# Attention steps issued in twos, a fourth exponential buffer and shorter filling pieces in a transformer layer kernel

**Profiler page.** One profiled execution on the slowest core, in us unless ns is written; L12 is line 12 of the kernel. 1 busy time (PEld: TensorE's weight loads), 2 busy tenths in 40 slices (PEclk: granted clock), 3 DMA queues, 4 the chain that ended last, 5 costly groups with the idle time before them and its releaser, 6 DMA issues.

```text
span 2124.5 us, 45606 instructions; the slowest of 8 cores (2107.0 to 2124.5 us)
## 1 busy us (share of the span) xinstructions
PE 2006.8 (94%) x16910; PEld 1108.5 (52%) x16910; DVE 1009.0 (47%) x1889; ACT 1178.5 (55%) x2250; POOL 212.0 (10%) x295
## 2 busy tenths in 40 slices
PE   3899999998999999998888899999999999999997
PEld 1566666665566656665454444444444444444444
DVE  2566666665556656566554433334242433332322
ACT  2677777768888888887788332323232323232322
POOL 2222332221011111100101000000000000000000
PEclk9999999999999999999999999999999999999999
DMA  8532333325364565541819725050405041323211
GB/s 295 152 103 100 112 107 108 101 91 98 88 112 92 109 119 101 100 82 61 171 58 187 140 51 124 16 120 7 118 20 119 21 102 38 85 55 85 50 43 41
DMA packets 138740, 200.70 MB, mean 94 GB/s; under 512 B 76896, under 2 KB 97696, under 8 KB 137632
## 3 DMA queue, kind: packets, MB, share of 16 engines
q1 hardware_dynamic: 97680, 162.13, 26.1%
q0 software_dynamic: 40848, 35.66, 12.3%
HBM read 164.39 MB, written 60.49 MB: 106 GB/s over the span
## 4 chain that ended last, share of the span: by engine, by line
PE 85%; DMA 6%; DVE 3%; ACT 2%; issue 2%; SPq 1%; POOL 0%; DVEq 0%; ACTq 0%; POOLq 0%
PE ps L976 21%; PE ps L963 21%; PE ps L772 10%; PE ps L950 10%; PE ps L994 6%; PE ps L763 6%; PE ps L865 5%; DMA s_wst<-win 2%; ACT s_PT L1023 1%; DMA x1s<-s_xre 1%; PE ps L899 1%; PE ps L999 1%; PE ps L744 1%; PE ps L876 1%; DVE s_accS L1481 1%
## 5 line engine op out<-in xcount | busy, mean ns | idle before, releaser
L1023 ACT ACTIVATE s_PT<-ps,s_k_btab 128x1024 bf16<-128x1024 f32 (+1 forms) x544 | 567.8, 1087 | 105.1 <-PE ps L994 85.7
L963 PE MATMUL ps<-s_fT,s_Wup 128*128 128x512 bf16 (+1 forms) x2304 | 456.5, 360 | 10.2 <-DVE s_accS L1481 6.2
L976 PE MATMUL ps<-s_Wdn,s_upT 128*128 128x512 bf16 (+1 forms) x2112 | 457.9, 379 | 0.0
L950 PE MATMUL ps<-s_KV,s_PT 128*128 128x130 bf16 x4224 | 338.2, 223 | 19.2 <-DVE s_accS L1481 18.0
L963 PEld LDWEIGHTS ps<-s_fT,s_Wup 128*128 128x128 bf16 x2304 | 210.0, 99 | 253.9 <-issue 14.1
L976 PEld LDWEIGHTS ps<-s_Wdn,s_upT 128*128 128x128 bf16 (+1 forms) x2112 | 207.5, 98 | 248.7 <-issue 0.7
L1178 ACT ACTIVATE s_rst<-ps 128x512 f32<-128x512 f32 (+1 forms) x288 | 159.2, 556 | 285.6 <-PE ps L963 281.9
L950 PEld LDWEIGHTS ps<-s_KV,s_PT 128*128 128x128 bf16 x4224 | 249.6, 98 | 122.6 <-issue 117.2
L1541 DVE TENSOR_TENSOR s_upT<-s_rst 128x512 bf16<-128x512 f32 (+1 forms) x288 | 183.5, 640 | 251.1 <-ACT s_rst L1178 249.7
L772 PE MATMUL ps<-s_Win,s_hT 128*128 128x512 bf16 (+1 forms) x1056 | 250.5, 386 | 18.3 <-POOL s_Win L1592 15.0
L994 PE MATMUL ps<-s_qT,s_KV 64*128 64x256 bf16 (+1 forms) x2176 | 211.8, 273 | 13.0 <-ACT s_PT L1023 10.3
(11 more groups left out here) (168 smaller groups left out, 1790.4 us busy)
## 6 DMA issues: line engine op xcount, KB each, us to landing
s_xin<-xp SPq DMA_DIRECT2D x32, 512.0 KB, 3.7
s_x1r<-x1s SPq DMA_DIRECT2D x32, 512.0 KB, 6.6
s_xres<-x1s SPq DMA_DIRECT2D x32, 512.0 KB, 6.5
yp<-s_yf SPq DMA_DIRECT2D x32, 512.0 KB, 3.7
s_wst<-win SPq DMA_DIRECT2D x5, 2048.0 KB, 27.8
s_xre<-xp SPq DMA_DIRECT2D x19, 512.0 KB, 3.7
x1s<-s_xre SPq DMA_DIRECT2D x19, 512.0 KB, 3.3
kp<-s_kf SPq DMA_DIRECT2D x32, 256.0 KB, 3.5
```

Source lines behind the costliest of these rows:

```text
L950: ins = pe.matmul(bank[6 + qt][:, s * VW:(s + 1) * VW], lhsT=pt[:, s, q0:q0 + 128], rhs=Vat(h, 2 * m + t), start=m == 0 and t == 0 and s == 0,
L963: ins = pe.matmul(bank[b][:, 0:ntk], lhsT=Wup[:, kc, c_ * 128:(c_ + 1) * 128], rhs=fT[gp % 2][:, kc, 0:ntk], start=kc == 0, stop=kc == 7, ...
L976: ins = pe.matmul(bank[b][0:nt, :], lhsT=upT[:, c_, kk * 128:kk * 128 + nt], rhs=Wdn[c_ // 8][:, c_ % 8, n * 512:(n + 1) * 512], start=c_ ...
L1023: act.activation(out=PT[n % NPT][:, :, 0:w], in_=ps[:, 2 + 2 * sl:4 + 2 * sl, 0:w], func=AF.Exp, bias=C["btab"][:, bi:bi + 1])._wait_ge(S[ ...
```

**Timings so far.**

| | before |
|---|---|
| median of 3 runs (lowest, highest) | 2131.44 us (2125.17, 2133.6) |
| the profiled execution: its time; span of its slowest core | 2126.0 us; 2124.5 us |
| span of the fastest core | 2107.0 us |
| busy TensorE, ScalarE, VectorE, over the span | 94%, 55%, 47% |
| from 500 to 1000 us: busy TensorE, ScalarE | 479.2 us, 431.1 us |
| from 1000 to 1140 us: busy TensorE, ScalarE | 121.9 us, 112.8 us |
| first and last exponential of attention | 467.5 us, 1187.1 us |
| granted TensorE clock, from 500 to 1140 us, by stretches | 0.95 to 1.00 |

**Reference program.**

```python
def diff_attend(q, k, v, q_pos, k_pos, lam, slopes):
    s1 = jnp.einsum('bqhd,bkhd->bhqk', q[..., :DIFF_DH], k[..., :DIFF_DH]) * scale
    s2 = jnp.einsum('bqhd,bkhd->bhqk', q[..., DIFF_DH:], k[..., DIFF_DH:]) * scale
    mask = (k_pos[None, :] // CHUNK) <= (q_pos[:, None] // CHUNK)
    dist = jnp.abs(q_pos[:, None] - k_pos[None, :]).astype(jnp.float32)
    bias = jnp.where(mask[None], -slopes[:, None, None] * dist[None], -jnp.inf)
    p = jax.nn.softmax(s1 + bias, axis=-1) - lam * jax.nn.softmax(s2 + bias, axis=-1)
    return jnp.einsum('bhqk,bkhv->bqhv', p, v)
...
o = jnp.concatenate([o_g, o_d], axis=-1)
x = x + rms(o @ w_out, g_post_mix)
f = jnp.square(jax.nn.relu(rms(x, g_pre_ffn) @ w_ff_up)) @ w_ff_down
x = x + rms(f, g_post_ffn)
```

**Patch.** Steps go in twos: scores of steps n+2 and n+3 (`ATT` n and n+1), values of n, filling, values of n+1, filling. Where the second step of a pair begins a head, all filling of the pair stands between the two values blocks. A fourth exponential buffer is placed over `rst1`, and the MLP's first norms use other scratch and wait for it. Filling work is cut into pieces of half the size (one W_out matmul of 512 columns, four transposes), the target is 0.35 us per step less 0.2 at a diagonal one, and no more than 0.7 us, less 0.2 per diagonal step, goes into a pair. Events of ScalarE and VectorE that belong to the filling work are moved between the two `ATT` events or behind them. On even diagonal steps the distance matmuls come ahead of the score matmuls.

```diff
@@ -22,7 +23,7 @@
 QG = 256
 NG = NT // 2
 VW = 130
-NPT = 3
+NPT = 4
 ACOL = 2 * VW
 ISQ_D = 1.0 / 32.0
 ISQ_H = 128.0 ** -0.5
@@ -121,9 +122,9 @@
     return steps
 
 
-SUBS = {"W1": 4, "W2": 4, "SP": 2}
-COST = {"KV": 0.45, "U": 0.45, "F": 0.25, "O": 0.7, "W0": 0.5, "W1": 0.435, "W2": 0.435, "SK1": 0.45, "SK2": 0.45,
-        "SS": 0.5, "SP": 0.45, "SSN": 0.5, "SPN": 0.25, "UP": 1.73, "DN": 6.9}
+SUBS = {"W0": 2, "W1": 8, "W2": 8, "SK1": 2, "SK2": 2, "SS": 2, "SP": 4}
+COST = {"KV": 0.45, "U": 0.45, "F": 0.25, "O": 0.7, "W0": 0.25, "W1": 0.218, "W2": 0.218, "SK1": 0.23, "SK2": 0.23,
+        "SS": 0.22, "SP": 0.22, "SSN": 0.5, "SPN": 0.25, "UP": 1.73, "DN": 6.9}
 
 
 def expand(events):
@@ -152,7 +153,9 @@
 
 
 EP_AFTER = [("EPB", 2), ("EPC", 3), ("EPD", 6), ("EPE", 8)]
-GAP_FILL = 0.45
+GAP_FILL = 0.1
+PAIR_FILL = 0.7
+DIAGONAL = 0.2
 
 
 def front_events():
@@ -248,7 +251,7 @@
     return out
 
 
-FILL = 0.32
+FILL = 0.35
 
 UNITS = [1, 1, 2, 1, 2, 1, 2, 2, 2, 2, 1]
 
@@ -307,42 +310,53 @@
     done = 0.0
     hold = 0
     cur = []
-    if True:
-        for i, n in enumerate(range(len(steps))):
-            gi, h, m, g = steps[n]
-            if h == 0 and m == 0:
-                if gi + 1 < NG:
-                    tl.append(("QL", gi + 1, 0, True, 0.0))
-                if gi >= 1:
-                    tl += [("GL", o, 0, True, 0.0) for o in TILES[2 * gi - 2:2 * gi]]
-
-            def value(n=n, m=m, g=g, hd=gi * 4 + h):
-
-                nonlocal late
+    stats = []
+    sums = []
+    due = []
+    base = list(itertools.accumulate(FILL - DIAGONAL * (s_[2] == s_[3]) for s_ in steps))
+    base = [v - 8 * FILL for v in base]
+    for n, (gi, h, m, g) in enumerate(steps):
+        hd = gi * 4 + h
+        if h == 0 and m == 0:
+            if gi + 1 < NG:
+                tl.append(("QL", gi + 1, 0, True, 0.0))
+            if gi >= 1:
+                tl += [("GL", o, 0, True, 0.0) for o in TILES[2 * gi - 2:2 * gi]]
+
+        if n % 2 == 0:
+            tl.append(("ATT", n, 0, True, 0.0))
+            tl += stats
+            tl.append(("ATT", n + 1, 0, True, 0.0))
+            tl += due
+            due = sums
+            sums = []
+            stats = []
+
+        between = n % 2 == 1 and m == 0
+        for part in range(2):
+            if part == (1 if between else 0):
                 tl.append(("PV", n, 0, True, 0.0))
-                if m < g:
-                    return
-
-                old = [d for d in late if d[0][1] <= hd // 2 - 2]
-                tl.extend((d[0][0], d[0][1], 0, True, 0.0) for d in sorted(old, key=lambda d: d[1]))
-                late = [d for d in late if d[0][1] > hd // 2 - 2]
-                tl.append(("EPA", hd, 0, True, 0.0))
-                if hd % 2 == 1:
-                    late += [[(e, hd // 2), w] for e, w in EP_AFTER]
-
-            tl.append(("ATT", n, 0, True, 0.0))
-
-            gap = m == 0 and n > 0
-            if not gap:
-                value()
+                if m == g:
+                    old = [d for d in late if d[0][1] <= hd // 2 - 2]
+                    tl.extend((d[0][0], d[0][1], 0, True, 0.0) for d in sorted(old, key=lambda d: d[1]))
+                    late = [d for d in late if d[0][1] > hd // 2 - 2]
+                    tl.append(("EPA", hd, 0, True, 0.0))
+                    if hd % 2 == 1:
+                        late += [[(e, hd // 2), w] for e, w in EP_AFTER]
+                continue
             for d in late:
                 d[1] -= 1
             for d in [d for d in late if d[1] <= 0]:
                 tl.append((d[0][0], d[0][1], 0, True, 0.0))
             late = [d for d in late if d[1] > 0]
             tl.extend(timed.get(n, []))
-            target = FILL * (n - 8) + (GAP_FILL if gap else 0.0)
-            while done < target - 1e-6 and n >= hold:
+            if n % 2 == 0:
+                spent = 0.0
+                room = PAIR_FILL - DIAGONAL * ((m == g) + (steps[n + 1][2] == steps[n + 1][3]))
+                if n + 1 < len(steps) and steps[n + 1][2] == 0:
+                    continue
+            target = base[n] + (GAP_FILL if between else 0.0)
+            while done < target - 1e-6 and n >= hold and spent < room:
                 if not cur:
                     if back and back[0][0] <= n:
                         cur = back.pop(0)[1]
@@ -351,8 +365,21 @@
                         break
                 ev = cur.pop(0)
                 done += ev[4]
+                spent += ev[4]
+                if ev[0] in ("WB", "SX", "SXN"):
+                    stats.append(ev)
+                    if ev[0] == "SXN":
+                        hold = n + 3
+                    continue
+                if ev[0] == "WC" and "WB" in [e[0] for e in stats]:
+                    sums.append(ev)
+                    continue
+                if ev[0] in ("SP", "SPN") and "SX" in [e[0][0:2] for e in stats]:
+                    tl += stats
+                    stats = []
+                assert not (ev[0] == "W1" and ev[3] and (sums or due))
                 tl.append(ev)
-                if ev[0] == "W0":
+                if ev[0] == "W0" and ev[3]:
 
                     hold = n + 2
                 if ev[0] == "SR":
@@ -362,8 +389,7 @@
                         at_step(n + 6 + 7 * j, ("WU", j))
                     at_step(n + 62, ("WU", 12))
                     at_step(n + 69, ("WU", 13))
-            if gap:
-                value()
+    tl += stats + due + sums
     assert max(timed) < len(steps)
     tl += cur
     for _, w in back:
@@ -566,7 +592,7 @@
     Eg = at("Eg", [128, 512], F32)
     a_end = cur[0]
     cur[0] = b0
-    PT = [at("PT%d" % i, [128, 2, 512]) for i in range(NPT)]
+    PT = [at("PT%d" % i, [128, 2, 512]) for i in range(3)]
     fxo_at = cur[0]
     qT = [at("qT%d" % i, [128, 2, 4, 128]) for i in range(2)]
     accS = at("accS", [128, 8, 2, VW], F32)
@@ -607,6 +633,7 @@
     x1r = at("x1r", [128, 1024], F32)
     oc0 = at("oc0", [64, 1024], where=cur[0])
     rst = [at("rst%d" % i, [128, 512], F32) for i in range(2)]
+    PT.append(at("PT3", [128, 2, 512], where=cur[0] - 2048))
 
     kv0 = max(cur[0], a_end)
     cur[0] = kv0
@@ -678,7 +705,7 @@
     for n, s_ in enumerate(steps):
         group_first.setdefault(s_[0], n)
         group_last[s_[0]] = n
-    ord_W0 = [e[1] for e in tl if e[0] == "W0"]
+    ord_W0 = [e[1] for e in tl if e[0] == "W0" and e[3]]
     posW = {o: i for i, o in enumerate(ord_W0)}
 
     def ntok(o):
@@ -845,15 +872,16 @@
                 full(ins, b)
             elif kind == "W0":
                 nt = ntok(o)
-                if o == 0:
+                if k == 0 and o == 0:
                     pe.wait_ge(S["sfs"], 8)
                     pe.wait_ge(S["glz"], 16)
-                else:
+                elif k == 0:
                     pe.wait_ge(S["eoc"], 2 * (place[(o - 1) // 2] + 1))
                     pe.wait_ge(S["gl%d" % slot[o]], 16 * (nth[o] + 1))
-                for kc in range(8):
+                for kc in range(4 * k, 4 * k + 4):
                     ins = pe.transpose(bkb[b][:, kc, 0:nt], ocs(o)[0:nt, kc * 128:(kc + 1) * 128], ident[0:nt, 0:nt])
-                full(ins, b)
+                if last:
+                    full(ins, b)
             elif kind in ("W1", "W2"):
                 nt = ntok(o)
                 n = 0 if kind == "W1" else 1
@@ -861,41 +889,42 @@
                     if posW[o] == 0:
                         pe.wait_ge(S["wout"], 16)
                     freed(pe, ("W0", o))
-                for kc in range(2 * k, 2 * k + 2):
-                    ins = pe.matmul(bank[b][0:nt, :], lhsT=oT[:, kc, 0:nt], rhs=Wout[:, kc, n * 512:(n + 1) * 512],
-                                    start=kc == 0, stop=kc == 7, skip_group_check=True)
+                ins = pe.matmul(bank[b][0:nt, :], lhsT=oT[:, k, 0:nt], rhs=Wout[:, k, n * 512:(n + 1) * 512],
+                                start=k == 0, stop=last, skip_group_check=True)
                 if last:
                     full(ins, b)
             elif kind in ("SK1", "SK2"):
                 m = o
-                if kind == "SK1":
+                if kind == "SK1" and k == 0:
                     pe.wait_ge(S["ks%d" % (m % 2)], 16 * (m // 2 + 1))
                 k0 = 0 if kind == "SK1" else 2
-                for kk in range(2):
-                    for h in range(4):
-                        ins = pe.transpose(bkb[b][:, kk * 4 + h, :], ksb[m % 2][:, k0 + kk, h * 128:(h + 1) * 128], ident[:, :])
-                full(ins, b)
+                for h in range(4):
+                    ins = pe.transpose(bkb[b][:, k * 4 + h, :], ksb[m % 2][:, k0 + k, h * 128:(h + 1) * 128], ident[:, :])
+                if last:
+                    full(ins, b)
             elif kind == "SS":
                 m = o
-                freed(pe, ("SK1", m))
-                freed(pe, ("SK2", m))
-                if m == 0:
-                    freed(pe, ("KV", 0))
-                    freed(pe, ("Q2", 0))
```

(47 more changed lines are left out.)

**Outcome.** New time over old: 1.0035, so close to no change.

The changed kernel took 2133.6 us (median of 20 runs) against 2129.9 us for the kernel before on the same chips: ratio 1.0035, 95% interval 1.0019 to 1.0051. It is slower by 0.35%, some 7 us, where 48 us less were forecast.

The account below looks back on a forecast made before the run. The prediction took TensorE to set the attention stage's pace, with ScalarE close behind. Its terms, 52 + 10 - 14 = 48 us off, gave 2084 us, 8 in 10 between 2060 and 2112.

Parts of the forecast that it names:

- Fewer changes of matmul kind: TensorE in the attention stage: score steps in twos save 0.19 us per pair, over 272 pairs 52 us.
- The loop between the engines: TensorE and ScalarE through two score slots: they stall each other perhaps 0.05 us a pair, 14 us lost.
- The way to the slower side: Attention stage: coupled pairs leave ScalarE waiting 0.3 us each for scores, 82 us against 62 gained, 2151 us; slower 0.04.
- ScalarE's idle time as 85.7 us: Attention stage: ScalarE sat idle 85.7 us waiting for scores, TensorE only 10.3 us waiting for exponentials.
- floor of 640 us for the stage: Attention stage: ScalarE's other work, some 50 us, leaves a floor near 640 us, against 672 forecast.
- The rest of the change: Attention stage: ceiling, lighter diagonal pairs and distance matmuls first on even steps remove bunches behind ScalarE's waits, about 10 us.
- The fourth buffer: Exponential buffers in the attention stage: the fourth only keeps the loop through two score slots from tightening; no size given.

**Why the prediction was wrong.**

The forecast was 48 us less; measured were 7 us more. The main cause: issuing the scores of two steps together does save TensorE time, but with only two score slots it makes TensorE and ScalarE wait for each other. TensorE's waits for exponentials went from 9.8 to 41.8 us in the 710 us looked at, and ScalarE's for scores from 99.6 to 117.6 us. The second cause is the thinned filling (matmuls of W_out and of the running streams) at the start of each head, which bared the copy of the value accumulator by VectorE: TensorE's waits for it went from 18.0 to 27.2 us.

What each part did, by kernels with a part left out or put back (ratio to the kernel before on the same chip; mean span of the eight cores, for which the kernel before has 2114 to 2115 us):

| kernel | ratio, 95% interval | mean core span |
|---|---|---|
| pairs alone | 1.0146 (1.0106 to 1.0186) | 2146.8 us |
| the whole change with three exponential buffers | 1.0099 (1.0076 to 1.0122) | 2136.6 us |
| the whole change | 1.0035 (1.0019 to 1.0051) | 2125.9 us |
| the whole change without the pairs | 1.0064 (1.0039 to 1.0088) | 2131.8 us |
| the whole change, filling put back at heads' starts | no interval | 2117.8 us (2 runs) |

**Fewer changes of matmul kind: right in kind, too large in sum.** The claim was 0.19 us per pair, 52 us in all. Eight score matmuls together take 0.54 us instead of 2 x 0.33, values followed by filling 0.46 us instead of 0.56 followed by scores, 0.2 us per pair in undisturbed stretches. The Trainium skill, TensorEngine Tiling (Array Packing), section Key Properties, says that changing the tiling mode drains the engine; by that rule the trace agrees, with about 0.1 us per change. Only 22 us arrived as busy time in the 710 us (82.1 to 79.3 ns per matmul). The product 0.19 x 272 took every pair as undisturbed. On core 7 the second four scores waited for their slot in 96 of 271 pairs; there the scores take 0.72 us besides the wait, and next to nothing is saved. An estimate from these figures, 175 x 0.2 and 96 x 0.04 us, is 39 us at full clock; the lower clock below takes up to 12 us of it on this core.

**The loop between the engines: the step that failed.** The prediction priced the waits through the two score slots at 0.05 us a pair, 14 us in all, from average work in steady flow. Measured were 32 us on TensorE's side, and the torn pairs took part of the 52 us as well. By the forecast the pairs were to gain 52 less 14, 38 us; measured, they gained 6 us added to the rest of the change, and alone they cost 31 us. The second scores of a pair now need an exponential that was not needed so early before, and the next scores come only after two value blocks and all filling. So either engine has less reserve against the other, and an uneven step can become a wait on one side and then on the other: in one stretch 0.5 us of small norm operations on ScalarE came before a wait of 0.63 us on TensorE, in another a load that landed late. With exponentials shortened by 0.2 us in full steps the changed kernel gained 22 us and the kernel before only 6, so about 16 us of the loss (7 to 26 by the intervals) hang on ScalarE's length alone. The way to the slower side that the prediction named was this one, at 82 us of waiting on ScalarE; its waits for scores rose by 18 us. The prediction also read ScalarE's idle time as 85.7 us; another 15.3 us ended with distance matmuls. Its floor of 640 us for the stage is not the sum of the 568 us of exponentials and some 50 us of other work that it names, which is 618 us; no term of its sum rests on that.

**The rest of the change: its sign depends on the pairs.** The ceiling, the lighter diagonal pairs and the distance matmuls put first were to gain 10 us. With all of the change but the pairs the kernel took 2137.3 us, 14 us more than before, and the waits for the accumulator's copy went from 18 to 42 us. Beside the pairs it is the other way: from pairs alone to the change with three buffers the mean core span falls by 10 us. The two intervals overlap a little, so this gain is less sure than the loss. What costs in either case is the filling at the heads' starts. By the order of the program, TensorE's work between a head's last values and the next head's first (scores and filling, estimated from the times of their blocks) fell from 1.15 us on average to 0.62, and stands under 0.8 us at 44 of 63 heads; the copy itself takes 0.70 us and can stand behind other work of VectorE. With the filling put back there, the mean core span fell from 2125.0 to 2117.0 us in the profiled execution.

**The fourth buffer: right in kind, without a price.** The prediction said only that it keeps the loop from tightening. With three buffers the changed kernel takes 14 us more and ScalarE waits 30 us for value matmuls.

**What was not in the sum: the clock.** The record of the granted clock shows 1.2 GHz for 49.5 us of the stage against 33.7 before (mean of 8 cores; 61.4 against 23.9 on core 7). One such stretch, in the changed kernel:

```profile
1149.81 1.06 ACT L1204 ACTIVATE s_fxn<-s_x1r 128x1024 bf16<-128x1024 f32 x1 [5.17 <-DMA s_x1r<-x1s]
...
1152.67 0.61 PE L1026 MATMUL ps<-s_qT,s_KV 64*128 64x256 bf16 x4 [5.77 <-ACT s_PT L1061]
...
1154.22 1.05 PE L979 MATMUL ps<-s_KV,s_PT 128*128 128x130 bf16 x8
...
1155.06 1.06 PE L892 MATMUL ps<-s_Wout,s_oT 128*128 128x512 bf16 x2
```

ScalarE stands 5.17 us for a load of the MLP's input, TensorE stands 5.77 us behind it, and then eight value matmuls take 0.84 us from start to start (1154.22 to 1155.06) instead of 0.46. TensorE was busy in 40.7 us of the time at 1.2 GHz against 27.4 before (mean of 8 cores). At half rate, these 13 us more cost up to 7 us, and up to 12 us on core 7 (43.4 against 20.3 us). Over more executions the increase is smaller: the mean granted clocks give 68 us at 1.2 GHz in the whole program for 15 executions of the changed kernel, and 57 to 60 us for 23 of the kernel before. In this stretch the lower clock follows a wait; that all of the increase comes from the waits is not shown. The Trainium skill, TensorE: Matmul & The Clock Gate, section Part 1, says that the throttled state, 1.2 GHz, is the idle one and that activity releases the throttle to 2.4 GHz; this stretch agrees, with the wait of 5.77 us ahead of the slow values.

**The account.** For core 7's 710 us: 22 us less of matmul work (the lower clock is in it), 32 us more waiting for exponentials, 9 us more for the accumulator, 11 us less for the transposed input of W_out, 3 us more in small items: 11 us longer for the same work. Its whole stage is 13 us longer, and 12 us on the mean of the cores. With the exponentials shortened, the change beat the kernel before with the same exponentials by 9 us, and with the filling at the heads' starts restored as well by 20 us. That a mechanism worth more is still hidden is not shown: there too TensorE waited 27.6 us for exponentials, in 32 waits of up to 7.1 us, and 24.9 us for the copy.

**Still open.** The last 64 steps lost 4 us (92.6 to 96.8 us, mean of the cores), while TensorE's waits for exponentials there rose from 6.6 to 17.6 us on core 7; two of ScalarE's, 5.2 and 5.3 us, ended with loads of the MLP's input, against 3.0 us in all before. Why these loads landed later was not tried. The distance matmuls put first, the ceiling, the diagonal allowance and the shorter pieces were not tried one by one either, nor was the fourth buffer without pairs.

**What to carry to other kernels.**

Before a cost per change of matmul kind is multiplied by the number of changes, look at what the regrouping does to the reserve between two engines that are both busy over 80%: issuing producers in twos on two slots took it away here (TensorE's waits for exponentials rose from 10 to 42 us), and average rates did not show that. Count filling work where it hides a fixed wait (here a 0.70 us copy at each head) by place and not by total. And price a buffer beside the order that needs it: pairs lost 31 us with three buffers and the old filling rules, and in the changed kernel the fourth buffer was worth 14 us.

**What the runs showed of the hardware.**

Four 64-row score matmuls take 0.33 us from their start to that of the values behind them and eight take 0.54 us; eight value matmuls take 0.56 us ahead of scores and 0.46 us ahead of 128-row filling, where full clock is granted and no wait falls in. Shortening full exponentials from 1024 to 768 elements (1.11 to 0.90 us) took 85 us of ScalarE's work out of the window (596 to 511 us) and moved the kernel before by only 6 us.
